# Weight blocks of 1 MB brought by two 512 KB transfers instead of one, in a hybrid Hyena, attention and expert kernel

**Profiler page.** The page is one execution under the profiler, slowest core; times in us unless marked ns, Lnnn a source line. Parts: engine busy times, 40 slices in busy tenths (PEclk is TensorE's granted clock), DMA queues, the critical chain, the costliest instruction groups (busy, mean ns, idle before and its releaser), DMA issues.

```text
span 1978.9 us, 23035 instructions
## 1 busy us (share of the span) xinstructions
PE 1860.8 (94%) x8862; PEld 1491.1 (75%) x8862; DVE 1335.1 (67%) x1207; ACT 1001.9 (51%) x895; POOL 75.2 (4%) x71
## 2 busy tenths in 40 slices
PE   7899898989989978888999999999999999999997
PEld 3677786777777756757788888888888888888886
DVE  3544934343343365855888888888888888888887
ACT  2422423211211223353667777776777776776764
POOL 3000320000000010002000000000000000000000
PEclk9899998999999997988899999999999999999999
DMA  8443345122212216341699998999989889999894
GB/s 331 175 181 149 123 175 211 66 74 97 85 64 106 85 64 264 132 192 49 251 351 342 354 365 330 345 344 360 352 328 367 343 336 355 339 356 348 344 357 153
DMA packets 68566, 477.07 MB, mean 241 GB/s; under 512 B 7531, under 2 KB 9036, under 8 KB 11548
## 3 DMA queue, kind: packets, MB, share of 16 engines
q1 hardware_dynamic: 66176, 469.79, 62.9%
q0 software_dynamic: 1264, 4.20, 0.6%
q10 hardware_dynamic: 1068, 2.29, 0.4%
HBM read 475.20 MB, written 1.05 MB: 241 GB/s over the span
## 4 chain that ended last, share of the span: by engine, by line
PE 89%; DVE 6%; issue 1%; DMA 1%; ACT 1%; POOL 0%; ACTq 0%; SPq 0%; DVEq 0%
PE ps L510 11%; PE ps L964 11%; PE ps L966 10%; PE ps L965 10%; PE ps L512 10%; PE ps L511 10%; PE ps L994 5%; PE ps L995 5%; PE ps L996 5%; DVE wlo L1397 2%; PE ps L932 2%; PE ps L528 1%; PE ps L982 1%; DMA raw<-w_oda 1%; PE ps L567 1%
## 5 line engine op out<-in xcount | busy, mean ns | idle before, releaser
L1397 DVE TENSOR_TENSOR wlo<-raw,whi 128x2048 fp32r<-128x2048 f32 x397 | 903.0, 2289 | 166.1 <-ACT whi L1045 165.2
L1045 ACT ACTIVATE whi<-raw 128x2048 fp32r<-128x2048 f32 x397 | 755.0, 1917 | 224.4 <-PE ps L966 98.9
L964 PE MATMUL ps<-whi,ghi 128*128 128x512 f32 x896 | 359.2, 401 | 1.7 <-DVE glo L1855 1.6
L966 PE MATMUL ps<-whi,glo 128*128 128x512 f32 x896 | 354.1, 395 | 0.0
L965 PE MATMUL ps<-wlo,ghi 128*128 128x512 f32 x896 | 353.9, 395 | 0.0
L510 PE MATMUL ps<-hhi,whi 128*128 128x512 f32 (+1 forms) x784 | 299.7, 382 | 45.1 <-DVE wlo L1397 45.0
L511 PE MATMUL ps<-hlo,whi 128*128 128x512 f32 (+1 forms) x784 | 294.6, 376 | 0.0
L512 PE MATMUL ps<-hhi,wlo 128*128 128x512 f32 (+1 forms) x784 | 294.4, 375 | 0.0
L510 PEld LDWEIGHTS ps<-hhi,whi 128*128 128x128 f32 x784 | 154.4, 197 | 84.8 <-DVE wlo L1397 49.6
L966 PEld LDWEIGHTS ps<-whi,glo 128*128 128x128 f32 x896 | 169.2, 189 | 39.6
L964 PEld LDWEIGHTS ps<-whi,ghi 128*128 128x128 f32 x896 | 169.3, 189 | 38.2 <-issue 1.8
(11 more groups left out here) (283 smaller groups left out, 1756.0 us busy)
## 6 DMA issues: line engine op xcount, KB each, us to landing
raw<-w_moe SPq DMA_DIRECT2D x337, 1024.0 KB, 5.7
raw<-w_ffn SPq DMA_DIRECT2D x33, 1024.0 KB, 5.5
raw<-w_ada SPq DMA_DIRECT2D x24, 1024.0 KB, 6.2
raw<-w_oda SPq DMA_DIRECT2D x24, 1024.0 KB, 5.3
raw<-w_in SPq DMA_DIRECT2D x10, 1024.0 KB, 7.0
raw<-w_oin SPq DMA_DIRECT2D x9, 1024.0 KB, 11.2
raw<-w_out SPq DMA_DIRECT2D x4, 1024.0 KB, 4.8
raw<-w_oout SPq DMA_DIRECT2D x4, 1024.0 KB, 7.0
```

The source lines that it names most:

```text
L964: mm(ps[bank][:], ghi[:, k], w[0], start=(k == 0), stop=False)
L966: m = mm(ps[bank][:], glo[:, k], w[0], start=False, stop=(k == KT - 1))
L1045: return nc.scalar.activation(dst, src, ACT.Copy, scale=scale)
L1397: vv.tensor_tensor(wlo[:, at % SPLIT], raw[:, slot], whi[:, at % SPLIT].bitcast(F32), ALU.subtract).then_inc(raw_free[slot], 1)
```

**Old kernel.**

| | before |
|---|---|
| median time | 1977.76 us |
| the profiled execution: its own time / span | 1980.77 us / 1978.9 us |
| TensorE busy | 1860.8 us (94%) |
| VectorE busy | 1335.1 us (67%) |
| ScalarE busy | 1001.9 us (51%) |
| SyncE's DMA queue | 66176 packets, 469.79 MB |
| share of the ending chain: PE / DVE / DMA | 89% / 6% / 1% |
| `raw<-w_moe`, 337 loads of 1024 KB, median from issue to landing | 5.7 us |
| `whi<-raw` on ScalarE, mean of one | 1917 ns |
| `wlo<-raw,whi` on VectorE, mean of one | 2289 ns |

**Reference program.**

```python
def swiglu(h, wg, wu, wd):
    return (jax.nn.silu(h @ wg) * (h @ wu)) @ wd
...
def moe_swiglu(h, router_w, router_b, wg, wu, wd):
    logits = (h @ router_w + router_b).astype(jnp.float32)
    top_val, top_idx = lax.top_k(logits, TOP_K)
    gates = jax.nn.softmax(top_val, axis=-1)
    combine = jnp.einsum("blk,blke->ble", gates, jax.nn.one_hot(top_idx, N_EXPERTS, dtype=jnp.float32)).astype(h.dtype)
    out = jnp.zeros_like(h)
    for e in range(N_EXPERTS):
        out = out + combine[..., e:e + 1] * swiglu(h, wg[e], wu[e], wd[e])
    return out
```

**Modification.**

`load` issues two transfers for a block, columns 0 to 1023 and columns 1024 to 2047 of all 128 partitions, one after the other from SyncE. Each raises the slot's semaphore by 16, so those who wait for a block wait for 32 for each use in place of 16. A row of a transfer becomes 4 KB long where it was 8 KB. Nothing else is different: the ring has six slots of 1 MB, and a consumer waits for both halves.

```diff
                     sp.wait_ge(raw_free[slot], uses - 1)
-                sp.dma_start(raw[:, slot, 0:n], src).then_inc(raw_loaded[slot], 16)
+                sp.dma_start(raw[:, slot, 0:n // 2], src[:, 0:n // 2]).then_inc(raw_loaded[slot], 16)
+                sp.dma_start(raw[:, slot, n // 2:n], src[:, n // 2:n]).then_inc(raw_loaded[slot], 16)
...
                 slot, uses = block_at(AT[kind, i])
-                pe.wait_ge(raw_loaded[slot], uses * 16)
+                pe.wait_ge(raw_loaded[slot], uses * 32)
...
                 slot, uses = block_at(j, turn, per)
-                act.wait_ge(raw_loaded[slot], uses * 16)
+                act.wait_ge(raw_loaded[slot], uses * 32)
```

**After the run.** Run time stayed within half a per cent, up by 0.16%.

| | before | after |
|---|---|---|
| median of 17 runs | 1977.76 us (1975.32 to 1979.19) | 1981.17 us (1978.43 to 1982.52) |
| ratio after / before, 95% interval | | 1.0016 (1.0009 to 1.0024) |
| the profiled execution: its own time / span | 1980.77 / 1978.9 us | 1982.18 / 1980.4 us |
| TensorE busy | 1860.8 us | 1863.8 us |
| SyncE's DMA queue | 66176 packets, 469.79 MB | 130256 packets, 469.82 MB |

The kernel became slower by 3.4 us, 0.16%: small, but outside the noise in this comparison. The packets doubled as planned. The 6.0 us are those of one half; from the first issue of a block to the landing of its second half it is 7.2 us (median from 1100 us on), where a whole block took 5.5 us.

What follows compares the result with a forecast made beforehand. The prediction took TensorE to bound the expert loop, with ring slack hiding later loads, and added 1 us for the w_oda waits to 1977.8 us, giving 1978.8 us, range 1975.0 to 1985.0.

Steps and rivals of the forecast that it cites:

- The expert loop is bound by TensorE: Expert loop, over half of the span: TensorE busy for all 400 us, no wait for a load, so no lengthening there.
- about 9 us of slack in the ring: Expert loop: loads land 5.7 us after issue, five other slots hold about 15 us of work; some 9 us cover delays.
- a full queue would carry near 400 GB/s: SyncE's DMA queue: 4 KB rows put between 426 and 356 GB/s; DMA share rises from 0.91 towards 1.
- The waits for `w_oda`: Second layer's modulation: 9 waits, 18.1 us, each growing by an issue and slower transfer; 4 us at most, 1 taken.
- Only these loads lie on the path: Whole kernel: loads lie on the path only in the second layer's modulation, 18.1 us in 9 waits for w_oda.
- The start moves by 1 or 2 us either way: Crowded start: may move 1 or 2 us either way, as shorter packets leave ScalarE's small transfers more turns.
- The sum: Whole kernel: 1977.8 us before plus 1 us for the w_oda waits gives 1978.8 us.
- Within 0.2%: Whole kernel: time within 0.2% of before, chance 0.76; faster 0.05, slower 0.19.
- The rival: After 950 us: completions and half rows cut the queue to 337 GB/s, kernel about 2009 us; no separate chance given.

Runs made afterwards that it cites:

- halves in the 29 late blocks alone: Only blocks 79 to 107 (second layer's modulation, input and output projection) in halves, against the kernel before: 1979.39 us beside 1979.17, ratio 1.0003.

**Why the prediction was right, and what its sum left out.**

**The main cause of the outcome: nearly all of the change falls into spare time, and what is left comes, on the chip where it was taken apart, from the 108 blocks ahead of the expert loop.** With halves in the 337 expert blocks alone the kernel took 1977.10 us beside 1976.99 us for the kernel before (ratio 1.0000, 0.9991 to 1.0009). With halves in the 108 blocks ahead of them alone it took 1981.01 us, and with all in halves 1981.25 us, on the same chip.

- *The expert loop is bound by TensorE, and about 9 us of slack in the ring cover a later load.* Right. TensorE is busy for all 400 us of a 400 us window before and after, and SyncE still waits 280 times for a slot that VectorE frees (551.5 us in all, before 699.1). The slack is somewhat smaller than the estimate: a block lay landed for 7.9 us before ScalarE took it (median from 1100 us on, 4.2 us at least), and for 6.1 us (4.3 us at least) in halves.
- *With rows of 4 KB a full queue would carry near 400 GB/s, above the 347 that the loop needs, and its share would rise from 0.91 towards 1.* Right: 410 to 416 GB/s where 8 KB rows had 424 to 426, and a share of 0.97 at 348 GB/s. A packet of 4 KB took 159 ns, one of 8 KB 309 ns (medians), so two short ones took 3% longer than a long one. The page "DMA: Bandwidth & Descriptors" of the Trainium skill advises, in "Measured (HBM→SBUF, 128 partitions, SWDGE, issued from GpSimd)", transfers of at least 1 MiB to reach 75% of the peak. The rule would have 512 KB transfers fall behind; here transfers of 512 KB that queue behind one another kept 96% of what those of 1 MB carried (410 of 426 GB/s).
- *The waits for `w_oda`, the weights of the second layer's modulation, grow by 4 us at most, I took 1.* Right in size, as far as ten traces can tell. From the first issue of the last three blocks of a modulation unit to the last landing it took 12.92 us in halves and 12.31 us whole (means of five traces each, standard error of the difference 0.26), and 0.1 us more in the last unit: 0.7 us of later landing together. The sum of the waits did not show it (16.0, 19.1 and 18.4 us in three traces of the change, 18.1 before), and what part of the 0.7 us reaches the end was not shown.
- *Only these loads lie on the path.* Not quite: that was read from the ring's blocks alone. At the start TensorE also waits 8.1 us for `w<-c_w`, a table that comes by ScalarE's queue. The wait was 8.3, 8.3 and 8.1 us in the three traces of the change, so nothing of the outcome hangs on it.
- *The start moves by 1 or 2 us either way.* With halves in the first 16 blocks alone the kernel took 1979.18 us beside 1979.17: no move that is the halves' doing. Some executions reach the first weight block 2 us later than others, and one of a kernel with whole blocks there did so as well (56.0 us, against 53.7 us in the trace of the kernel before). That ScalarE's small transfers get more turns was not tested by itself.
- *The sum, 1977.8 + 1 = 1978.8 us.* Too small by 2.4 us: the median was 1981.17 us, inside the stated range. No run isolates the missing part. The forecast counted issues and transfers and let every stage keep its speed, but TensorE's clock did not stay the same: the changed kernel's mean granted clock was 0.9661 and 0.9662 where the kernel before had 0.9670 and 0.9672, so 1.9 and 2.0 us more of the span, at most, were lost at 1.2 GHz in the two comparisons that list it. Whether this makes the kernel longer, or only goes with the change, is open. The same extra loss stood beside 4.3 us more time on one chip and 1.1 us more on the other (means), and halves in the expert loop alone lost 0.9 us less and were no faster. Nor was one place found: halves in the 29 late blocks alone lost 1.3 us more at half clock, with no slower median (1979.39 beside 1979.17).
- *Within 0.2%, with a chance of 0.76.* It came so at 0.16%, with some luck: the same change cost 0.22% in a second comparison and 0.04% in a third.
- *The rival, a queue down to 337 GB/s and 2009 us.* It did not come, the loop's queue carried 348 GB/s. What it looks like was seen in a kernel split by partitions: 229 GB/s, ScalarE waiting 519.1 us for loads in 1000 us, 2523.73 us.

What stays open: the size of the cost. It differed between the comparisons, and whether the chip is the reason is not settled, as each chip gave one comparison and their intervals touch or overlap. The full change was 4.3 us slower (ratio 1.0022, 1.0013 to 1.0031) where the kernel before took 1976.99 us, 3.4 us slower (1.0016, 1.0009 to 1.0024) where it took 1977.76, and 0.6 us slower (ratio 1.0004, 0.9995 to 1.0013) where it took 1979.31. The extra loss at half clock was alike on the chips; the time besides it, span x clock, was not (2.3 us more than before on one, 1.0 us less on the other, standard errors near 0.5). No run explains that. Averaged over the three comparisons (3.4, 4.3 and 0.6) the change costs about 2.8 us, 0.14%.

**What to carry to other kernels.**

When the consumer of a load ring is the bottleneck and the issuer waits for slots, price a change of the transfers at zero for as long as the full queue still carries more than the loop needs; here halves in the loop, with a DMA share of 0.96 in place of 0.91, cost nothing. Look for a price where the ring runs dry and an engine waits for a block that was just issued; here the last block of such a place landed 0.6 us later. Below 0.3% do not read a difference off two traces, and repeat on a second chip: here one kernel's half-clock stretches moved by 4 or 5 us between two executions, and the difference between two kernels by 3.7 us between two chips.

**What was not expected.**

Cutting each block by partitions and not by columns made the kernel 28% slower (2523.73 us, ratio 1.2777), though rows stayed 8 KB and each block still took two transfers of 512 KB. The DMA share was 1.02 and the rate 229 GB/s, 54% of the 426 GB/s of transfers over all 128 partitions. The page "SBUF — State Buffer" of the Trainium skill accounts for it in "Door 1: The DMA port swizzle (why `[64,N]` ≈ `[32,N]`)": the rate hangs on how many of SBUF's 16 ports the partitions reach, and partitions 0 to 63 all lie on the eight even ports. The trace agrees, with a little more than half the rate, and a packet of 8 KB took 591 ns in place of 309 ns (medians); that single transfers in turn fill one half of the ports and then the other was not tested by itself.

The second issue of a pair took 0.43 us where the first took 0.33 us in most blocks ahead of the loop, and at the very start, with nine transfers issued in the first 6.46 us, the tenth issue took 7.19 us (in the first trace after). TensorE's idle time for the blocks of this stage was 1.1 us in one wait, as before.
